# Stick-breaking scores of two heads from 64 rows each, and one bank for the blocks of keys

**Trace summary.** The page is one execution under the profiler, slowest core; times in us unless marked ns, Lnnn a source line. Parts: engine busy times, 40 slices in busy tenths (PEclk is TensorE's granted clock), DMA queues, the critical chain, the costliest instruction groups (busy, mean ns, idle before and its releaser), DMA issues.

```text
span 999.3 us, 11840 instructions; the slowest of 8 cores (996.1 to 999.3 us)
## 1 busy us (share of the span) xinstructions
PE 977.4 (98%) x4562; PEld 804.3 (80%) x4562; DVE 651.5 (65%) x585; ACT 481.6 (48%) x617; POOL 322.2 (32%) x266
## 2 busy tenths in 40 slices
PE   6999999999999999999999999999999999999996
PEld 5877888888888888878888888888877788877885
DVE  3899776666665765764565426775374578569886
ACT  5854333333334333353446224644463576458773
POOL 0398876664664665602000000552000002010000
PEclk9999999999999999999999999999999999999998
DMA  9546656736636556568985527533562299999940
GB/s 278 184 158 232 229 203 200 230 118 200 219 129 200 163 185 200 192 200 263 296 306 185 169 92 244 189 106 99 170 206 85 70 298 303 348 338 327 325 139 21
DMA packets 55352, 202.37 MB, mean 203 GB/s; under 512 B 5248, under 2 KB 5760, under 8 KB 45440
## 3 DMA queue, kind: packets, MB, share of 16 engines
q1 hardware_dynamic: 53712, 196.37, 59.4%
q10 hardware_dynamic: 1584, 5.24, 2.1%
HBM read 160.70 MB, written 40.89 MB: 202 GB/s over the span
## 4 chain that ended last, share of the span: by engine, by line
PE 89%; DVE 4%; POOL 2%; DMA 2%; issue 1%; ACT 1%; SPq 0%; POOLq 0%; DVEq 0%; ACTq 0%
PE ps L1646 28%; PE ps L1648 28%; PE ps L1647 28%; PE ps L1881 1%; DVE left_ring L1256 1%; DMA raw<-in_x_t 1%; DMA ring_def<-in_w_in_q 1%; PE ps L1900 1%; ACT square_out L774 1%; PE ps L1892 1%; POOL sums L622 1%; POOL rstd L623 0%; DVE rights L1248 0%; POOL sums L717 0%; PE ps L1767 0%
## 5 line engine op out<-in xcount | busy, mean ns | idle before, releaser
L1646 PE MATMUL ps<-rights,left_ring 128*128 128x512 f32 x624 | 245.0, 393 | 8.8 <-DVE rights L1227 6.8
L1647 PE MATMUL ps<-rights,left_ring 128*128 128x512 f32 x624 | 243.6, 390 | 0.0
L1648 PE MATMUL ps<-rights,left_ring 128*128 128x512 f32 x624 | 243.5, 390 | 0.0
L1646 PEld LDWEIGHTS ps<-rights,left_ring 128*128 128x128 f32 x624 | 117.7, 189 | 35.3 <-issue 10.1
L1647 PEld LDWEIGHTS ps<-rights,left_ring 128*128 128x128 f32 x624 | 117.7, 189 | 24.9 <-issue 0.5
L1648 PEld LDWEIGHTS ps<-rights,left_ring 128*128 128x128 f32 x624 | 117.7, 189 | 24.7
L1256 DVE TENSOR_TENSOR left_ring<-block_sums,left_ring 128x512 fp32r<-128x512 f32 x80 | 80.7, 1019 | 23.8 <-ACT left_ring L841 23.8
L1256 DVE TENSOR_TENSOR left_ring<-unit_raw,left_ring 128x512 fp32r<-128x512 f32 x60 | 77.1, 1286 | 19.5 <-ACT left_ring L841 19.5
L841 ACT ACTIVATE left_ring<-unit_raw 128x512 fp32r<-128x512 f32 x60 | 37.6, 632 | 92.0 <-PE ps L1648 83.1
L653 POOL TENSOR_TENSOR block_sums<-unit_raw 128x512 f32<-128x512 f32 x40 | 56.2, 1404 | 45.4 <-DVE left_ring L1256 39.8
L841 ACT ACTIVATE left_ring<-block_sums 128x512 fp32r<-128x512 f32 x80 | 50.0, 626 | 32.9 <-PE ps L1648 32.0
(11 more groups left out here) (427 smaller groups left out, 2257.2 us busy)
## 6 DMA issues: line engine op xcount, KB each, us to landing
ring_def<-down_steps SPq DMA_DIRECT2D x25, 512.0 KB, 8.9
unit_raw<-in_ffn_w_gate SPq DMA_DIRECT2D x22, 512.0 KB, 6.9
unit_raw<-in_ffn_w_up SPq DMA_DIRECT2D x22, 512.0 KB, 5.6
down_raw<-in_ffn_w_down SPq DMA_DIRECT2D x11, 1024.0 KB, 9.1
down_steps<-down_sums SPq DMA_DIRECT2D x11, 1024.0 KB, 5.4
down_steps<-hid_sums SPq DMA_DIRECT2D x11, 768.0 KB, 8.7
ring_def<-in_ffn_w_gate_up SPq DMA_DIRECT2D x7, 1024.0 KB, 9.2
ring_gh<-down_steps SPq DMA_DIRECT2D x12, 512.0 KB, 8.4
```

The source lines that it names most:

```text
L1646: pe.matmul(dst, lh, rh, start=first, stop=False, skip_group_check=read_on_the_way)
L1647: pe.matmul(dst, lh, rl, start=False, stop=False, skip_group_check=read_on_the_way)
L1648: return pe.matmul(dst, ll, rh, start=False, stop=last, skip_group_check=read_on_the_way)
```

**Timings so far.**

- median of the runs: 1001.99 us (lowest 1001.76)
- the profiled execution's own time: 1001.11 us
- its span, slowest core: 999.3 us (cores 996.1 to 999.3)
- TensorE busy: 977.4 us, 98%
- VectorE, ScalarE, GpSimd busy: 651.5, 481.6, 322.2 us
- granted TensorE clock, by core: 0.994 to 0.998
- stretch of the 8 heads: about 735 to 812 us

**Computes.**

```python
def stick_breaking_attention(q, k, v):      # (B, H, S, 64); blocks of 128 queries
    ...
        z = jnp.einsum('bhtd,bhsd->bhts', qb, kb,
                       preferred_element_type=jnp.float32) * scale
        ...
        strict = s_idx < t_idx
        log_beta = jax.nn.log_sigmoid(z)
        log_1m = jnp.where(strict, jax.nn.log_sigmoid(-z), 0.0)
        suffix = lax.cumsum(log_1m, axis=log_1m.ndim - 1, reverse=True) - log_1m
        a = jnp.where(strict, jnp.exp(log_beta + suffix), 0.0)
        outs.append(jnp.einsum('bhts,bhsd->bhtd', a.astype(v.dtype), vb))
```

**Modification.** The scores of both heads of a group are issued together, ahead of the even head, each from its own 64 rows of one copy of q and of the keys, alternating between the halves. The even head keeps banks 2 and 3, the odd head takes 0 and 1. The two clears of q's copies go, and the two copies out of PSUM become one. All parts of the keys from the third on pass through bank 7, each waiting until the part before it has been copied; the u projection moves from bank 1 to 7, the gating product from 7 to 6, the memory's keys to banks 7, 3, 2, 3. The rounding of one block of the memory's keys moves from head 0 to head 2.

```diff
-            ("q_even", [P, SBW // P, P], F32), ("q_odd", [P, SBW // P, P], F32), ("q_row", [P, SBW], F32),
+            ("q_cols", [P, SBW // P, P], F32), ("at_q_row", [P, SBW // P, P], F32), ("q_row", [P, SBW], F32),
...
         def key_bank(idx):
-            return (2, 3)[idx] if idx < 2 else idx % 2
+            return (2, 3)[idx] if idx < 2 else 7
...
         def mem_key_bank(j):
-            return j % 2 if j < 4 else 6 + j % 2
+            return (7, 3, 2, 3)[j] if j < 4 else 6 + j % 2
+
+        def score_banks(odd):
+            return bank((2, 0)[odd], 2)
...
-            pool.memset(q_even[HD:P, :, :], 0.0).then_inc(mix["padded"], 1)
-            pool.wait_ge(mix["padded"], 1)
-            pool.memset(q_odd[0:HD, :, :], 0.0).then_inc(mix["padded"], 1)
-            pool.wait_ge(mix["padded"], 2)
...
-            later = {0: [N_K[1], N_MK[0]], 4: [N_MK[1]], 6: [N_MV[0], N_MV[0] + 1], 7: [N_WO, N_WO + 1]}
+            later = {0: [N_K[1]], 2: [N_MK[0]], 4: [N_MK[1]], 6: [N_MV[0], N_MV[0] + 1], 7: [N_WO, N_WO + 1]}
...
-                z = bank(2, 2)
+                z = score_banks(n % 2)
...
-            dve.tensor_copy(q_even[0:HD, :, :], turned_q[0:HD]).then_inc(mix["q_full"], 1)
-            dve.tensor_copy(q_odd[HD:P, :, :], turned_q[HD:P]).then_inc(mix["q_full"], 1)
+            dve.tensor_copy(q_cols[:, :, :], turned_q).then_inc(mix["q_full"], 1)
...
-                if idx in (2, 3):
-                    pe.wait_ge(mix[("vg", "u")[idx - 2]], 1)
-                elif idx >= 4:
-                    pe.wait_ge(mix["k_done"], idx - 1)
+                if idx == 2:
+                    pe.wait_ge(mix["u"], 1)
+                elif idx >= 3:
+                    pe.wait_ge(mix["k_done"], idx)
...
-            def scores(n):
-                pe.wait_ge(mix["k_done"], 2 * (n // 2) + 2)
-                if n:
-                    pe.wait_ge(sb_att["keep"], n)
+            def scores(g):
+
+                pe.wait_ge(mix["k_done"], 2 * g + 2)
+                if g:
+                    pe.wait_ge(sb_att["keep"], 2 * g)
                 else:
-                    pe.wait_ge(mix["q_full"], 2)
-                q = (q_even, q_odd)[n % 2]
-                z = bank(2, 2)
+                    pe.wait_ge(mix["q_full"], 1)
+                    pe.wait_ge(mix["vg"], 1)
                 for c in range(0, S, BANK):
-                    pe.matmul(z[:, c:c + BANK], q[:, n // 2, :], k_t[:, n // 2, c:c + BANK], start=True, stop=c + BANK < S)
-                pe.matmul(z[:, S - P:S], ident_bf[:, :], causal_neg[:, :], start=False, stop=True)\
-                  .then_inc(sb_att["z"], 1)
+                    for odd in range(2):
+                        rows = slice(odd * HD, (odd + 1) * HD)
+                        pe.matmul(score_banks(odd)[:, c:c + BANK], q_cols[rows, g, :], k_t[rows, g, c:c + BANK],
+                                  start=True, stop=c + BANK < S)
+                for odd in range(2):
+                    pe.matmul(score_banks(odd)[:, S - P:S], ident_bf[:, :], causal_neg[:, :], start=False, stop=True)\
+                      .then_inc(sb_att["z"], 1)
...
+                if 0 < j < 4:
+                    pe.wait_ge(sb_att["keep"], SBH - 1)
...
             for n in range(SBH):
-                scores(n)
+                if n % 2 == 0:
+                    scores(n // 2)
```

More of the change, by code:

```diff
@@ L123, in build @@
         x_lo = sb("x_lo", [P, NK, S], F32R)
-        k_t, u_row, vg_row, q_even, q_odd, q_row, ws_raw = overlay(
+        k_t, u_row, vg_row, q_cols, _, q_row, ws_raw = overlay(
             ("k_t", [P, SBW // P, S], F32), ("u_row", [P, SW], F32), ("vg_row", [P, SW], F32),
-            ("q_even", [P, SBW // P, P], F32), ("q_odd", [P, SBW // P, P], F32), ("q_row", [P, SBW], F32),
+            ("q_cols", [P, SBW // P, P], F32), ("at_q_row", [P, SBW // P, P], F32), ("q_row", [P, SBW], F32),
             ("ws_raw", [P, G, P], F32))
@@ L421, in build @@
         mix = sems("mix", "v", "v_done", "k", "k_done", "q_done", "vg", "u", "bn", "stats", "rstd", "centred", "gained",
-                   "vn", "mixed", "out_a", "const", "masked", "ws_turned", "ws", "padded", "q_turned", "q_full")
+                   "vn", "mixed", "out_a", "const", "masked", "ws_turned", "ws", "q_turned", "q_full")
         sb_att = sems("sb", "z", "keep", "suffix", "attn", "turned", "attn_t", "halves", "copied", "av")
@@ L1027, in _ @@
             act.wait_ge(ring_used, used(N_U + 1))
-            act.activation(u_row[:, :], bank(1), ACT.Gelu_apprx_tanh).then_inc(mix["u"], 1)
+            act.activation(u_row[:, :], bank(7), ACT.Gelu_apprx_tanh).then_inc(mix["u"], 1)
             def mem_keys(j):
@@ L1449, in _ @@
             dve.wait_ge(mix["q_turned"], 1)
-            dve.wait_ge(mix["padded"], 2)
             turned_q = bank(6).rearrange("p (c t) -> p c t", t=P)
-            dve.tensor_copy(q_even[0:HD, :, :], turned_q[0:HD]).then_inc(mix["q_full"], 1)
-            dve.tensor_copy(q_odd[HD:P, :, :], turned_q[HD:P]).then_inc(mix["q_full"], 1)
+            dve.tensor_copy(q_cols[:, :, :], turned_q).then_inc(mix["q_full"], 1)
             next_lo(N_U)
@@ L1482, in gate @@
                     at = slice(g * GD, (g + 1) * GD)
-                    dve.scalar_tensor_tensor(u_row[:, at], bank(7)[:, at], small[:, g:g + 1], u_row[:, at],
+                    dve.scalar_tensor_tensor(u_row[:, at], bank(6)[:, at], small[:, g:g + 1], u_row[:, at],
                                              ALU.add, ALU.mult).then_inc(mix["out_a"], 1)
-            later = {0: [N_K[1], N_MK[0]], 4: [N_MK[1]], 6: [N_MV[0], N_MV[0] + 1], 7: [N_WO, N_WO + 1]}
+            later = {0: [N_K[1]], 2: [N_MK[0]], 4: [N_MK[1]], 6: [N_MV[0], N_MV[0] + 1], 7: [N_WO, N_WO + 1]}
             for n in range(SBH):
@@ L1868, in _ @@
             rows_part(pe, 0, x_hi, x_lo, 1, ring_hi(N_VG + 1), ring_lo(N_VG + 1), own).then_inc(ring_used, 1)
-            own_rows(1, N_U, x_hi, x_lo, own)
-            def scores(n):
-                pe.wait_ge(mix["k_done"], 2 * (n // 2) + 2)
-                if n:
-                    pe.wait_ge(sb_att["keep"], n)
-                else:
-                    pe.wait_ge(mix["q_full"], 2)
-                q = (q_even, q_odd)[n % 2]
-                z = bank(2, 2)
+            own_rows(7, N_U, x_hi, x_lo, own)
+            def scores(g):
+                pe.wait_ge(mix["k_done"], 2 * g + 2)
+                if g:
+                    pe.wait_ge(sb_att["keep"], 2 * g)
+                else:
+                    pe.wait_ge(mix["q_full"], 1)
+                    pe.wait_ge(mix["vg"], 1)
                 for c in range(0, S, BANK):
-                    pe.matmul(z[:, c:c + BANK], q[:, n // 2, :], k_t[:, n // 2, c:c + BANK], start=True, stop=c + BANK < S)
-                pe.matmul(z[:, S - P:S], ident_bf[:, :], causal_neg[:, :], start=False, stop=True)\
-                  .then_inc(sb_att["z"], 1)
+                    for odd in range(2):
[5 more added lines that the diff above has]
+                      .then_inc(sb_att["z"], 1)
             def turns(n):
@@ L1939, in _ @@
                         at = slice(g * GD, (g + 1) * GD)
-                        mm = pe.matmul(bank(7)[:, at], ws_t[:, g, :], vg_row[:, at], start=True, stop=True)
+                        mm = pe.matmul(bank(6)[:, at], ws_t[:, g, :], vg_row[:, at], start=True, stop=True)
                     mm.then_inc(mix["mixed"], 1)
@@ L1968, in _ @@
             pe.wait_ge(mix["out_a"], G)
+            pe.wait_ge(xkv["k_done"], 1)
             mem_values(0, 0, (0,))
```

**Outcome.** Run time went down by 0.58%.

The changed kernel took 0.9942 of the time before (95% interval 0.9925 to 0.9958). On the 1001.99 us before, that is 996.2 us, 5.8 us less (by the interval 4.2 to 7.5). The ratio goes by the undisturbed executions (after the change 996.01 and 995.4 us), as in others the cores of one die ran at a lower granted clock, which lifts the plain medians to 1034.99 us after and 1030.64 us before.

What follows compares the result with a forecast made beforehand. The prediction took TensorE to bound the stretch of the heads' scores. Four pairs saving 1.1 us each give 4.4 us, of which later stages may eat 0.5; it forecast 997.8 us, range 995.5 to 1000.8.

Steps and rivals of the forecast that it cites:

- TensorE bounds the stretch, so what its queue saves there reaches the end: TensorE, busy every microsecond from 735 to 812 us: time taken from its queue reaches the end unless another engine comes last.
- The 0.5 us that the later stages were expected to eat: Stages after the heads, with transfers near their limit, may take back 0.5 us of the saving.
- Two pieces of one product, in order, so five turns for eight pieces: Score products of a pair on TensorE: halves overlap only partly, so eight pieces take five turns of 0.43 us, 2.15.
- 2.4 us for a pair, 1.1 saved, 4.4 in all: Scores of two heads: 2.4 us with entry, masks and leaving the mode, against 3.5 before; 1.1 saved four times, 4.4 us.
- The odd head's weights just fit: Odd head's turning, sigmoids, scan and product, 6.5 us with hand-overs, fit inside 7.0 us of keys and values on TensorE.
- The single bank for the keys costs nothing: Keys through one bank: the needed copy of 0.6 us fits within the 1.04 us of unstacking and turns.
- The two clears and two copies for the padded q, off the path: Cleared copies of q, 0.5 us twice on GpSimd and 0.7 twice on VectorE, are off the path.

**Why the prediction held in direction and was too small in size.**

**Main cause.** TensorE bounds this stretch, and score pieces of the two row halves (the two heads of a group) run side by side on it. Eight score pieces of 64 rows take 1.92 us, where eight of 128 rows take 3.43. With the 128 rows put back, and with them the two cleared copies of q, the kernel returned to 1.0003 of the time before and the stretch of the heads grew from 71.09 to 76.84 us. With 64 rows but each head's scores by themselves, it took 1.0024 of the time before. So it is the overlap that pays, and neither the narrower product alone nor the new order alone.

**TensorE bounds the stretch, so what its queue saves there reaches the end: right.** The stretch lost 5.57 us and the kernel 5.8. The 0.5 us that the later stages were expected to eat did not show: on the traced core they took 187.0 us before and 187.4 after, and the medians of the eight cores are 187.0 and 187.1. (Two cores took 188.1 after the change; two took 187.7 in the kernel with the 128 rows put back.)

**Two pieces of one product, in order, so five turns for eight pieces: this step failed.** The score pieces start in pairs and take four turns. The five were read from a total. In the trace before, sixteen pieces of the values product took 1.02 us. The prediction fitted that with nine turns of 0.107 us (0.96) and called the overlap partial. Eight turns (0.86) and 0.16 us for changing the mode (TensorE's setting for products of part of its rows or columns) fit as well, and that is what happens. The starts decide, and they stood in the trace before: cut narrowly at the values product, it shows two pieces from one start, with four weight loads.

```profile
758.96 0.20 PEld L1900 LDWEIGHTS ps<-attn_t,v_sb 128*64 128x64 f32 x4 [0.35 <-issue]
758.96 0.33 PE L1900 MATMUL ps<-attn_t,v_sb 128*64 128x128 f32 x2
```

Even with both products of the even head issued ahead of the odd head's, the stretch was 71.12 us, so alternating in the program is not what lets the halves meet. The Trainium skill, "TensorE: Matmul & The Clock Gate", section "Part 3: Packing small matmuls — row/col tiling", says that products at different tile positions run concurrently, and that they still start strictly in program order. This case's traces agree with the first (pairs of starts 6 or 7 ns apart). On the second the measurement differs: strictly in order, the odd head's first piece would have had to wait for the start of the even head's last, and eight pieces would have taken about seven steps of 0.43 us, 3.0 in all, where 2.00 us were measured. This rests on a second run: with each head's scores by themselves, the pieces of one half start 0.43 us apart, so the pieces that start together belong to different halves.

**2.4 us for a pair, 1.1 saved, 4.4 in all: mis-sized.** The 2.4 us were 2.15 for five turns, 0.2 for leaving the mode and 0.05 for entry and masks. From the start of the scores to the keys that follow, a pair takes 737.78 - 735.77 = 2.01 us, with 0.09 before it to enter the mode, 2.10 in all. Four turns of 0.43 are 1.72 of it. The other 0.38 us are 0.09 of entry, 0.10 more in the first turn, 0.10 more in the last and 0.09 for the two masks. So the turns were put 0.43 us too high, and mode and masks 0.13 too low, which hid part of the error. Before, scores to keys took 1.75 us for each head, 3.49 for two: 1.48 more than the 2.01. The 0.09 of entry is made up where the odd head's scores used to stand: turns to keys take 0.80 us, turns to scores took 0.88. From scores to scores a middle pair went from 19.20 to 17.72 us, 1.48 saved. Three pairs saved 1.45 to 1.48 us and the last one 1.16, 5.57 in all. The forecast, 997.8 us, took off 4.2, between the 4.4 and the 3.9 that are left with the 0.5 for the later stages; 996.2 us came.

With each head's scores by themselves, a visit to the 64-row mode cost 0.29 us more than products of 128 rows. The Trainium skill, "TensorEngine Tiling (Array Packing)", section "Key Properties", says that a change of tiling mode drains TensorE. The 0.29 us fit that; the drain itself no trace here shows.

**The odd head's weights just fit: right.** The odd head's two sigmoids, scan and product were to take 6.5 us, with the copy of the even head's turned weights, inside 7.0 us of keys and values on TensorE. In a middle pair VectorE finishes the odd head's product at 768.23 + 1.23 = 769.46 us and TensorE turns it at 769.71, 0.25 us later (VectorE's and TensorE's timeline of the changed kernel):

```profile
765.90 2.29 DVE L1488 TENSOR_TENSOR_SCAN keep<-keep 128x1024 f32<-128x1024 f32 x1 [2.46 <-ACT keep L1056]
768.23 1.23 DVE L1492 TENSOR_TENSOR beta<-beta,keep 128x1023 f32<-128x1023 f32 x1
...
769.71 1.04 PE L1893 MATMUL ps<-ident,beta 128*128 128x128 f32 x8
```

**The single bank for the keys costs nothing: right; a wait that the new order uncovers was missed.** No part of the keys waited. In the last pair TensorE idles 0.17 us before the memory's third block of keys, and from turns to keys 1.22 us pass (798.86 - 797.64), where 0.80 is usual in this kernel and 0.88 passed from turns to scores at this place before. The third block may start only when the first is copied out of PSUM, and that copy stands on ScalarE behind two roundings of 1.91 us:

```profile
796.59 1.91 ACT L782 ACTIVATE ring_i_r<-ring_def 128x2048 fp32r<-128x2048 f32 x1
798.38 0.65 ACT L1033 ACTIVATE mem_k<-ps 128x256 f32<-128x256 f32 x2
...
797.64 1.04 PE L1893 MATMUL ps<-ident,beta 128*128 128x128 f32 x8
798.86 0.36 PE L1643 MATMUL ps<-m_hi,ring_j_r 128*128 128x256 f32 x1 [0.17 <-issue]
```

The kernel before has the same wait, and its copy comes as late, 0.75 us after the turns began. But there the odd head's scores stand between the turns and the block, and TensorE does not idle:

```profile
802.40 0.65 ACT L1034 ACTIVATE mem_k<-ps 128x256 f32<-128x256 f32 x2
...
801.65 1.04 PE L1892 MATMUL ps<-ident,beta 128*128 128x128 f32 x8
...
804.28 0.36 PE L1646 MATMUL ps<-m_hi,ring_j_r 128*128 128x256 f32 x1
```

The kernel with the 128 rows put back, which keeps the new order, has the same 0.17 us. That the copy is what it waits for is read from the order of waits and the times; no run moved the copy. By the changed kernel's banks (7 for the first block, 2 for the third) the third would not have to wait for this copy at all; no run took the wait out.

**The two clears and two copies for the padded q, off the path: nothing speaks against it.** No run took them out alone. In the kernel before, the clears are over at 683.3 us and the copies at 725.6, and without them the scores begin no earlier: 735.77 us against 735.64 on the traced cores.

**What to carry to other kernels.**

Where two products each use half of TensorE's rows, issue them together: here eight pieces took 1.92 us in place of 3.43, and a visit to the mode cost about 0.3 us. Cut out alone, a 64-row product cost the same as a padded one with the mode change on top, so it was a loss (1.0024 of the time before). To tell full from partial overlap, read the starts of single pieces in a trace and not the total of a group. And when products are moved ahead, look for the waits that they covered where they stood, here 0.17 us of idle TensorE.

**What was not expected of the hardware.**

TensorE overlapped the halves though all four pieces of the even head were issued ahead of the odd head's: 71.12 us for the stretch against 71.09 with the halves in turn. The order in the program shows only in the starts within a pair, 12 to 14 ns apart against 6 or 7. How it hands the pieces to the halves, and how far ahead it looks beyond four pieces, no run here shows; the trace does not name the half of a piece.
